# Attention products issued for two units in a series, sample units laid out by halves of the partitions

**Profile.** The page is one execution under the profiler, slowest core; times in us unless marked ns, Lnnn a source line. Parts: engine busy times, 40 slices in busy tenths (PEclk is TensorE's granted clock), DMA queues, the critical chain, the costliest instruction groups (busy, mean ns, idle before and its releaser), DMA issues.

```text
span 1377.1 us, 23822 instructions
## 1 busy us (share of the span) xinstructions
PE 1362.7 (99%) x8300; PEld 1257.0 (91%) x8300; DVE 1082.7 (79%) x1639; ACT 809.3 (59%) x1215; POOL 138.8 (10%) x137
## 2 busy tenths in 40 slices
PE   8999999999999999999999999999999999999997
PEld 8998999999999999999988999987888888888886
DVE  5868989876766664456699889757999999999987
ACT  6455558425333333343655585346888888888885
POOL 3100003002000000001000030022022022021010
PEclk9999999999999999999999999999999999999999
DMA  6542244444544444444433444497999999999991
GB/s 239 165 129 93 93 146 145 144 145 157 162 144 145 139 149 140 139 141 149 149 101 93 138 154 156 146 360 290 404 396 392 398 385 376 399 384 372 402 349 58
DMA packets 83402, 298.31 MB, mean 217 GB/s; under 512 B 9585, under 2 KB 10865, under 8 KB 83313
## 3 DMA queue, kind: packets, MB, share of 16 engines
q1 hardware_dynamic: 77472, 277.73, 57.1%
q0 software_dynamic: 5408, 18.72, 4.7%
q10 hardware_dynamic: 432, 0.66, 0.1%
HBM read 285.50 MB, written 11.58 MB: 216 GB/s over the span
## 4 chain that ended last, share of the span: by engine, by line
PE 95%; DVE 3%; ACT 1%; DMA 0%; issue 0%; ACTq 0%; DVEq 0%
PE ps L1492 20%; PE ps L1494 19%; PE ps L1493 19%; PE ps L1787 10%; PE ps L1791 10%; PE ps L1788 10%; PE ps L1593 1%; PE ps L1823 1%; PE ps L1569 1%; DVE wlo L931 1%; PE ps L1609 1%; PE ps L1778 0%; DMA raw<-w_mix 0%; PE ps L1750 0%; PE ps L1686 0%; DVE whi L937 0%
## 5 line engine op out<-in xcount | busy, mean ns | idle before, releaser
L931 DVE TENSOR_TENSOR wlo<-raw,whi 128x1024 fp32r<-128x1024 f32 x231 | 285.5, 1237 | 123.6 <-ACT whi L549 115.4
L1006 DVE TENSOR_TENSOR mwlo<-mraw,mwhi 128x1024 fp32r<-128x1024 f32 x290 | 343.8, 1221 | 30.0 <-ACT mwhi L549 25.3
L549 ACT ACTIVATE mwhi<-mraw 128x1024 fp32r<-128x1024 f32 x290 | 304.2, 1061 | 61.1 <-PE ps L1791 57.9
L549 ACT ACTIVATE whi<-raw 128x1024 fp32r<-128x1024 f32 (+1 forms) x207 | 216.7, 1049 | 193.5 <-DMA raw<-w_mix 119.3
L1492 PE MATMUL ps<-xuh,whi 128*128 128x336 f32 x576 | 183.8, 319 | 2.4 <-DVE wlo L1020 1.9
L1493 PE MATMUL ps<-xul,whi 128*128 128x336 f32 x576 | 182.1, 316 | 0.0
L1494 PE MATMUL ps<-xuh,wlo 128*128 128x336 f32 x576 | 181.9, 316 | 0.0
L1492 PE MATMUL ps<-xnh,whi 128*128 128x336 f32 (+1 forms) x544 | 174.8, 321 | 0.0
L1494 PE MATMUL ps<-xnh,wlo 128*128 128x336 f32 (+1 forms) x544 | 170.9, 314 | 0.0
L1493 PE MATMUL ps<-xnl,whi 128*128 128x336 f32 (+1 forms) x544 | 170.8, 314 | 0.0
L1787 PE MATMUL ps<-mwhi,xeh 128*128 128x512 f32 x384 | 152.9, 398 | 0.3 <-ACT xeh L549 0.3
(11 more groups left out here) (324 smaller groups left out, 2645.4 us busy)
## 6 DMA issues: line engine op xcount, KB each, us to landing
mraw<-w_moe SPq DMA_DIRECT2D x292, 512.0 KB, 8.1
raw<-w_mix SPq DMA_DIRECT2D x159, 512.0 KB, 3.5
raw<-w_ffn SPq DMA_DIRECT2D x72, 512.0 KB, 3.5
x<-x_in SPq DMA_DIRECT2D x4, 336.0 KB, 5.2
tok_d<-xt POOLq DMA_DIRECT2D x6, 224.0 KB, 4.3
ysum_d<-zero POOLq DMA_DIRECT2D x3, 448.0 KB, 11.0
ysum<-ysum_d POOLq DMA_DIRECT2D x3, 448.0 KB, 11.3
o_y<-nt SPq DMA_DIRECT2D x8, 168.0 KB, 1.9
```

Source lines behind the costliest of these rows:

```text
L549: return nc.scalar.activation(out, in_, ACT.Copy)
L931: v.tensor_tensor(wlo[c % RING][:, :, :], raw[c % RING][:, :].rearrange("p (k n) -> p k n", n=P), f32(whi[c % RING][:, :, :]), ALU.subtrac ...
L1006: v.tensor_tensor(mwlo[q % MRING][:, :, :], mraw[q % MRING][:, :].rearrange("p (k n) -> p k n", n=512), f32(mwhi[q % MSPLIT][:, :, :]), AL ...
```

**Starting point.**

- time, median of 3 runs: 1380.67 us (1379.32 to 1381.51)
- time of the profiled execution: 1379.76 us
- its span in the profile: 1377.1 us, mean granted TensorE clock 0.995 of full speed
- busy: PE: 1362.7 us (99%)
- busy: DVE: 1082.7 us (79%)
- busy: ACT: 809.3 us (59%)
- chain that ended last, by engine: PE 95%, DVE 3%, ACT 1%

**Computes.**

```python
def sink_softmax(s, mask, sinks):
    s = jnp.where(mask, s, -jnp.inf)
    sk = sinks[:, :, None, None]
    m = jnp.maximum(jnp.max(s, axis=-1, keepdims=True), sk)
    p = jnp.exp(s - m)
    return p / (jnp.sum(p, axis=-1, keepdims=True) + jnp.exp(sk - m))
...
# sample tokens; the prompt's banded attention has the same form, in blocks of 128
s = jnp.einsum('bqkgd,bskd->bkgqs', qg, kk, preferred_element_type=jnp.float32) * ATT_SCALE
p = sink_softmax(s, mask, sinks.reshape(N_KV_HEADS, GROUP).astype(jnp.float32))
o = jnp.einsum('bkgqs,bskd->bqkgd', p.astype(vv.dtype), vv).reshape(b, s_new, ATT_W)
...
# each layer, around it
z = hn @ p['w_in'][l]                    # q, k, v, recurrent inputs, two merge gates
merged = sigmoid(ga) * (att @ w_att_proj) + sigmoid(gr) * (rec @ w_rec_proj)
x = x + merged @ w_out                   # then a dense SwiGLU, or top-2-of-8 experts
```

**Patch.** Score and value products are issued on odd and even stages in turn, each for two units in one series; a unit's result goes to half a PSUM bank, and ACT copies two results out together. In `values` the loop over the key heads g becomes the inner one. In units of kind D, the score product of sample i and key head g takes the rows of g and writes the partitions of half i (before: of half g), into the bank of g; mask, weights and value products follow that layout, and two small DVE operations at the start exchange halves of the sinks.

```diff
--- before.py
+++ after.py
@@ -329,7 +329,7 @@
         def att_part(u):
 
             kind, i = ATT_UNITS[u]
-            o = ps[7]
+            o = ps[7][:, 256 * (u % 2):256 * (u % 2) + 256]
             if kind == "A":
                 return qkx[:, 2 * i:2 * i + 2, 0:P], o[:, 0:256].rearrange("p (k n) -> p k n", k=2)
             if kind == "B":
@@ -630,6 +630,8 @@
 
                 def pt_copy(u):
                     act.wait_ge(pt_mm, u0 + u + 1)
+                    if u >= 2:
+                        act.wait_ge(pv_mm, u0 + u - 1)
                     src = ps[6][:, :].rearrange("p (i n) -> p i n", i=4)
                     kind, _ = ATT_UNITS[u]
                     if kind in "AB":
@@ -641,7 +643,7 @@
                         copy(pt[u % 2][0:few, 2:4, :], src[0:few, 2:4, :]).then_inc(pt_copied, 1)
 
                 def out(u):
-                    act.wait_ge(pv_mm, u0 + u + 1)
+                    act.wait_ge(pv_mm, u0 + min((u // 2 + 1) * 2, NU))
                     dst, src = att_part(u)
                     copy(dst, src).then_inc(o_evac, 1)
 
@@ -677,14 +679,16 @@
                     copy(qkx[:, t, :], ps[c % 2][:, 0:T]).then_inc(z_evac, 1)
 
 
-                for s in range(NU + 2):
+                for s in range(NU + 3):
                     c = c0 + C_I + s - 1
                     if 1 <= s <= N_I:
                         hi(c + 2)
                     if 1 <= s <= NU:
                         pt_copy(s - 1)
-                    if s >= 2:
-                        out(s - 2)
+                    if s >= 3 and s % 2:
+                        out(s - 3)
+                        if s - 2 < NU:
+                            out(s - 2)
                     if 1 <= s <= N_I:
                         act.wait_ge(pe_chunk, c + 1)
                         if s >= 3:
@@ -964,7 +968,11 @@
                     v.scalar_tensor_tensor(out=two(sp_e), in0=lam, scalar=-1.0, in1=lam, op0=ALU.mult, op1=ALU.max).then_inc(c_ready, 1)
                     step(v.tensor_scalar(two(sp_q), lam, -1.0, 0.0, ALU.mult, ALU.max))
                     a, b = PAR["sinks"]
-                    step(v.tensor_scalar(nsink[:, :].rearrange("p (l k) -> p l k", l=2), par[:, :, a:b], -1.0, None, ALU.mult))
+                    negated = nsink[:, :].rearrange("p (l k) -> p l k", l=2)
+                    step(v.tensor_scalar(negated[:, :, :], par[:, :, a:b], -1.0, None, ALU.mult))
+                    top, bottom, d = slice(0, 64), slice(64, P), SINK0["D"]
+                    step(v.tensor_scalar(negated[bottom, :, d:d + 1], par[top, :, a + d:a + d + 1], -1.0, None, ALU.mult))
+                    step(v.tensor_scalar(negated[top, :, d + 1:d + 2], par[bottom, :, a + d:a + d + 1], -1.0, None, ALU.mult))
                 elif part == 1:
                     ve.wait_ge(sp_exp, 1)
                     step(v.tensor_scalar(sp_p[:, :], sp_e[:, :], 2.0, None, ALU.add))
@@ -1080,19 +1088,11 @@
                     ve.wait_ge(s_mm, u0 + u + 1)
                     if u >= 2:
                         ve.wait_ge(pt_mm, u0 + u - 1)
-                    if kind == "D":
-                        for g in range(2):
-                            r = slice(64 * g, 64 * g + 64)
-                            ins = v.scalar_tensor_tensor(
-                                out=sp[q][r, 0:n * w].rearrange("p (i w) -> p i w", i=n),
-                                in0=ps[2 + 2 * q + g][r, 0:n * w].rearrange("p (i w) -> p i w", i=n), scalar=HD ** -0.5,
-                                in1=mask[r, :].unsqueeze(1).to_broadcast([64, n, w]), op0=ALU.mult, op1=ALU.add)
-                    else:
-                        per = n * w // 2
-                        for g in range(2):
-                            ins = v.scalar_tensor_tensor(
-                                out=sp[q][:, g * per:(g + 1) * per], in0=ps[2 + 2 * q + g][:, 0:per], scalar=HD ** -0.5,
-                                in1=mask[:, 0:per], op0=ALU.mult, op1=ALU.add)
+                    per = n * w // 2
+                    for g in range(2):
+                        ins = v.scalar_tensor_tensor(
+                            out=sp[q][:, g * per:(g + 1) * per], in0=ps[2 + 2 * q + g][:, 0:per], scalar=HD ** -0.5,
+                            in1=mask[:, 0:per], op0=ALU.mult, op1=ALU.add)
                     step(ins)
                     step(v.tensor_reduce(mx[q][:, 0:n], sp[q][:, 0:n * w].rearrange("p (i w) -> p i w", i=n), AX, ALU.max))
                     step(v.scalar_tensor_tensor(out=neg[q][:, 0:n], in0=mx[q][:, 0:n], scalar=-1.0, in1=ns, op0=ALU.mult, op1=ALU.min))
@@ -1563,8 +1563,7 @@
                                 ins = mm(bank[:, 128 * i:128 * i + 128], qkx[r, 2 * k + i, 0:128], qkx[r, 8, 0:128], start=True, stop=True)
                             elif kind == "D":
                                 b = 2 * k + i
-                                w = ATT_W["D"]
-                                ins = mm(bank[r, w * i:w * i + w], qt[r, 128 + 64 * b:192 + 64 * b], kc[r, b, :], start=True, stop=True)
+                                ins = mm(bank[64 * i:64 * i + 64, 0:ATT_W["D"]], qt[r, 128 + 64 * b:192 + 64 * b], kc[r, b, :], start=True, stop=True)
                             elif i == 0 and kind == "B":
                                 ins = mm(bank[:, 0:256], qkx[r, k, 128:256], qkx[r, 8, 0:256], start=True, stop=True)
                             elif i == 0:
@@ -1597,31 +1596,35 @@
                     kind, k = ATT_UNITS[u]
                     q = u % 2
                     pe.wait_ge(pt_copied, 2 * (u0 + u + 1))
-                    if u >= 1:
+                    if u >= 2 and u % 2 == 0:
                         pe.wait_ge(o_evac, u0 + u)
-                    for g in range(2):
-                        r = slice(64 * g, 64 * g + 64)
-                        if kind == "A":
-                            for i in range(2):
-                                ins = mm(ps[7][r, 128 * i:128 * i + 128], vp[:, 0, r], pt[q][:, 2 * g + i, :], start=True, stop=True)
-                        elif kind == "B":
-                            for t in range(2):
-                                ins = mm(ps[7][r, 0:128], vp[:, t, r], pt[q][:, 2 * g + t, :], start=t == 0, stop=t == 1)
-                        elif kind == "C":
-                            mm(ps[7][r, 0:128], vp[:, 1, r], pt[q][:, g, :], start=True, stop=False)
-                            ins = mm(ps[7][r, 0:128], vp[:, 2, r], pt[q][:, 2 + g, :], start=False, stop=True)
-                        else:
-                            for i in range(2):
-                                b = 2 * k + i
-                                out = ps[7][r, 64 * i:64 * i + 64]
-                                mm(out, vc[:, b, r], pt[q][:, i, r], start=True, stop=False)
-                                ins = mm(out, vnew[:, b, r], pt[q][:, 2 + i, r], start=False, stop=True)
+                    o = ps[7][:, 256 * q:256 * q + 256]
+                    for i in range(2):
+                        for g in range(2):
+                            r = slice(64 * g, 64 * g + 64)
+                            if kind == "A":
+                                ins = mm(o[r, 128 * i:128 * i + 128], vp[:, 0, r], pt[q][:, 2 * g + i, :], start=True, stop=True)
+                            elif kind == "B":
+                                ins = mm(o[r, 0:128], vp[:, i, r], pt[q][:, 2 * g + i, :], start=i == 0, stop=i == 1)
+                            elif kind == "C":
+                                ins = mm(o[r, 0:128], vp[:, 1 + i, r], pt[q][:, 2 * i + g, :], start=i == 0, stop=i == 1)
+                        if kind == "D":
+                            b = 2 * k + i
+                            half = slice(64 * i, 64 * i + 64)
+                            for g in range(2):
+                                r = slice(64 * g, 64 * g + 64)
+                                mm(o[r, half], vc[:, b, r], pt[q][:, g, half], start=True, stop=False)
+                            for g in range(2):
+                                r = slice(64 * g, 64 * g + 64)
+                                ins = mm(o[r, half], vnew[:, b, r], pt[q][:, 2 + g, half], start=False, stop=True)
                     ins.then_inc(pv_mm, 1)
 
 
                 for s in range(NU + 1):
-                    if s + 1 < NU:
+                    if s == 0 or s % 2 and s + 1 < NU:
                         scores(s + 1)
+                    if s % 2 and s + 2 < NU:
+                        scores(s + 2)
                     if s < N_I:
                         pe.wait_ge(z_evac, N_IN * l + C_I + s - 1)
                         tokens = kept(l) if s >= 2 else slice(0, T)
@@ -1630,7 +1633,9 @@
                         turn(s)
                     if s == 1:
                         pe.wait_ge(vcache_loaded, 16 * (l + 1))
-                    if s >= 1:
+                    if s >= 2 and s % 2 == 0:
+                        values(s - 2)
+                    if s >= 2 and (s % 2 == 0 or s == NU):
```

**Outcome.** Change in run time: -0.82%.

| | before | after |
|---|---|---|
| median | 1380.84 us (1379.32 to 1381.51, 4 runs) | 1368.2 us (1367.84 to 1370.69, 4 runs) |
| ratio after to before | | 0.9918, 95% interval 0.9903 to 0.9932 |
| profiled execution | 1379.76 us, span 1377.1 us | 1368.22 us, span 1366.4 us |

The account below looks back on a forecast made before the run. PE was taken to bound layer 0's attention, busy for the whole 93 us. Loop order 4, D values 1.6 and pairing 3.4 us sum to 9 us, 8 kept: 1372.5 us, range 1365 to 1379 us.

Parts of the forecast that it names:

- the pairing: Score and value products in series: every second change into and out of the scores saved, 17 at 0.2 us, 3.4 us.
- the loop order: Value products, key head innermost: neighbours fall on different array halves and overlap, 0.15 us less for 13 units per layer, 4 us.
- the strongest way to the other side: D's scores stop running side by side, DVE comes late for transposes: 1385 us; slower by over 0.2% had chance 0.07.
- the values alone: Value products of D units, 0.89 us each: the new order may save 0.2 us in 8 units, 1.6 us.
- a loss that the prediction kept 1 us for: Attention chunks: DVE, at 89% of its stage, may hold up a chunk's low part; 8 of 9 us kept.

**Why the prediction was right in its total and wrong in its terms.**

The prediction said 1372.5 us, 8 us less; measured were 1368.2 us, by the ratio 11.3 us less. The direction, the place and PE as the bound were right. That the sum came out near was luck: an error in one term was made up for by errors in two others.

**The main cause** has two parts that add up. PE changes less often between tile shapes (the whole array for chunks and transposes, 64 columns for values, 64 rows for scores): with the pairing alone the kernel took 1372.92 us, 6.1 us less than before (3.9 to 8.4 us). And the sample units (D) use the parts of the array side by side: with the D units alone changed it took 1374.44 us, 4.4 us less (2.8 to 5.9 us). Together 10.5 us, of 11.3 us measured for the whole change; the difference is within the intervals.

**Why shapes cost.** Before, every stage (one chunk and the small products issued beside it) went from chunk and transposes to values, to scores and back to a chunk: three changes. After, two stages have three between them: two stages of B units take 10.58 us instead of 11.14 us, and without the 0.05 us that the loop order gives such a pair that is 0.17 us for each of the three changes less. In a kernel whose only edit put values ahead of the transposes, with the same records and waits but four changes in a stage, the time rose by 4.1 us (2.6 to 5.7 us); the attention took 1.9 us more in each layer for 15 changes more, some 0.13 us a change. Inside a series the second unit, which has waits of its own, adds no such gap: two units' values take 1.03 us where one took 0.60 us. Nor does a step that changes operands and PSUM bank and keeps the shape. In a stage of the changed kernel that has no values and scores behind its transposes, from the last chunk product to the second product of the next chunk:

```profile
99.76 0.32 PE L1494 MATMUL ps<-xnh,wlo 128*128 128x336 f32 x1
99.92 0.60 PE L1592 MATMUL ps<-cst,sp 128*128 128x128 f32 x4
...
100.51 0.32 PE L1493 MATMUL ps<-xnl,whi 128*128 128x336 f32 x1
```

The transposes start 0.16 us after the chunk product, the distance at which chunk products follow each other, and the 0.59 us from there are four transposes of 0.11 us and one chunk product. The Trainium skill, "TensorEngine Tiling (Array Packing)", section "Key Properties", says that changing the tiling mode, not just the tile, drains TensorE; this case agrees that the change of mode costs and the change of tile does not, but what PE does in the 0.13 to 0.17 us no run shows.

**The step that failed: the loop order.** The prediction read 0.60 us for eight value records, against 1.04 us in a row, as an overlap only where the order passes from one key head to the other, and took 4 us, its largest term, from making the key head the inner loop. With that order alone, in kinds A, B and C, the kernel took 1379.89 us, ratio 1.0002 (0.9993 to 1.0012): nothing. The old order already overlapped as far as it could; only between two units in a series did the new one give 0.05 us a pair. The timeline before shows it; this is the first tenth of a microsecond of a B unit's values, and then a D unit's values from their start, both before:

```profile
128.30 0.34 PE L1609 MATMUL ps<-pt,vp 128*64 128x128 f32 x2
...
161.50 0.33 PE L1617 MATMUL ps<-pt,vc 128*64 128x64 f32 x2
161.66 0.28 PE L1618 MATMUL ps<-pt,vnew 128*64 128x64 f32 x2
161.78 0.33 PE L1617 MATMUL ps<-pt,vc 128*64 128x64 f32 x4
161.90 0.33 PE L1618 MATMUL ps<-pt,vnew 128*64 128x64 f32 x4
162.07 0.28 PE L1617 MATMUL ps<-pt,vc 128*64 128x64 f32 x2
```

Each value product has two records, each transpose one. Two value records of the B unit start within the first 0.1 us, though four transposes of as many columns need 0.44 us in the chain, 0.11 us a record. At the start of a D unit's values, when one half alone is under way, the two records of a product with the cached values (L1617) go ahead of the two of the next product (L1618), 0.16 us and then 0.12 us a matmul, so two records that start together belong, as I read it, to different halves. The program issues the second L1618 product ahead of the third L1617 product, the first of the other half; the rows have four L1617 records, two products, at 161.78 us, and the next L1618 at 161.90 us. A product of one half thus starts while earlier products of the other half still wait, but only a short way ahead: two matmuls of a half, as in B, are hidden fully, four of a half, as in D, only in the middle, where four records appear together. That is why the order was worth nothing in A, B and C and, as I read it, something in D. The Trainium skill, "TensorE: Matmul & The Clock Gate", section "The mechanism", has matmuls start strictly in program order; for two column halves this trace differs, and the trace decides.

**D's scores: the strongest way to the other side, and it went the other way.** The prediction feared that scores that cross from one row half to either column half would no longer run side by side, and counted no gain. Before, a unit's products used only the two tiles on the array's diagonal (rows of g, columns of g). After, they use all four tiles of 64x64. The first tenth of a microsecond of a unit's scores, before and after:

```profile
150.99 0.33 PE L1567 MATMUL ps<-kc,qt 64*64 64x136 f32 x2
```

```profile
148.49 0.35 PE L1566 MATMUL ps<-kc,qt 64*64 64x136 f32 x4
```

Four records are under way instead of two, and with the D units alone changed the scores of one took 0.39 instead of 0.61 us. Its values took 0.62 instead of 0.89 us, 0.27 us less, where the prediction had counted 0.2 us. Scores and values make 3.9 us in 8 units, against 1.6 us predicted for the values alone.

**The pairing** was priced at 3.4 us, for 17 changes of 0.2 us into and out of the scores; alone it saved 6.1 us. The price of a change was near, the count was not: with the pairing alone the records change shape some 22 times fewer in each layer, since the values lose theirs too, and PE was busy for 6.85 us less, 0.16 us a change. Against this stands a loss that the prediction kept 1 us for. In the attention before, PE had nothing to wait for; after the whole change it stood idle there for 0.54 us in layer 0 and 1.38 us in layer 1, for the low parts of the chunk's weights on DVE, which was busy for 82.42 of 93 us before. So PE was busy for 11.2 us less in the attention of both layers, and 9.3 us of that reached the time: close to one to one, as the prediction said, but not quite, and a further saving on PE there will meet DVE.

Not settled: 1.5 us of the difference between the two profiled spans come from a stretch ahead of the experts in which the granted clock was 0.91 before and 1.00 after; three of six profiled kernels showed that drop, and no run here ties it to the change. Nor was it tested apart whether D's values gained by their new order or by their new layout.

**What to carry to other kernels.**

Count the changes of tile shape between the small products of a stage, not only the products: here each cost 0.13 to 0.17 us, and grouping products of one shape took them from some 52 to 30 in a layer's attention. Lay out small products so that neighbours fall on all four 64x64 tiles rather than on a diagonal of two. Before giving a loop order a price, look at the starts of single records: what seems to run one behind the other may already run side by side.

**What the hardware showed that was not expected.**

Matmuls on one column half of the array start ahead of earlier matmuls on the other half that still wait, a short way: turning the loops round changed the time of 26 units by nothing (ratio 1.0002), while a D unit's values took 0.89 us with four products of one half in a row and 0.62 us in the new order and layout. And one exchange in the order of products with unchanged records, which adds 15 changes of shape in each layer, cost 4.1 us.
